# Rows and keys stored by channel, a reordered VectorE list and a later decode softmax in a one-layer hybrid decoder step

## The chip, the cores and the metric

The kernel runs on one core of one Trainium2 chip. The metric is the device time of one execution in microseconds (us). Five engines work in parallel and meet at semaphores: TensorE (PE, matrix products and transposes), VectorE (DVE), ScalarE (ACT), GpSimd (POOL), and SyncE (SP), which here only issues DMA transfers. A wait on a semaphore stops the engine that waits, with everything queued behind it.

## The reference

One layer of a decoder, for a prompt of 512 tokens and 8 single-token samples. A combined projection feeds two mixers, and their gated outputs go through one output projection.

```python
q_a, k_a, v_a, z_a, qkv_b, z_b, beta_in, a_in = split_projection(rmsnorm(yp, g_pre[l]), w_in[l])
q_a, k_a = partial_rope(q_a, pos_p), partial_rope(k_a, pos_p)
o_a = dilated_attention_prompt(q_a, k_a, v_a)          # samples: over 3 x 128 cached keys + own key
o_b, conv_new, s_new = deltanet_branch(qkv_b, conv0, s0, ...)   # conv width 4, SiLU, delta rule
yp = output_sublayer(yp, o_a, z_a, o_b, z_b, w_out[l], g_post[l])
# also returned: the rotated keys, the values and the last three pre-convolution rows,
# of prompt and samples, and the delta states
```

Mixer A is windowed attention with 8 heads of 128; mixer B is a gated delta rule with 8 heads, behind a causal convolution of its queries, keys and values. The new keys, values and convolution rows are outputs, token by token in the reference's layout.

## The kernel before

Activations lie with channels on the 128 partitions and tokens in the free dimension: 512 prompt tokens and 8 sample tokens, 520 columns. A projection tile makes 128 output channels of all tokens. Each fp32 product is split into three products of rounded parts (`h_hi*w_hi`, `h_lo*w_hi`, `h_hi*w_lo`), lines 553 to 555. A tile takes 2 halves of the tokens times 4 quarters of the contraction, so 8 segments of 12 matmuls.

The 64 input tiles are worked head by head, 8 tiles (stages j = 0 to 7) for each of 8 heads: key, value and query of mixer B, gate of B, query, key and value of A, gate of A. Head 0 is written out, heads 1 to 7 are one loop per engine. Everything else (convolution, delta rule, attention, decoding) is written as Python generators; each engine calls `step(work)` once after (TensorE) or before (the others) each segment. So a head has 64 steps, and step n is stage n // 8, segment n % 8. `idle(n)` in a generator lets n steps pass. Within a step the generators of the list run in the order of the list. This order is fixed when the program is built, and each engine works through its own list strictly in that order; only semaphores tie the lists together. An "eighth" is one step, an eighth of a tile.

Between the steps stands the work that feeds the projection: ScalarE copies a loaded weight quarter to `w_hi` (L954) at even segments and copies out a finished half tile (L981) at segments 0 and 4. VectorE makes `w_lo` of quarters 0 and 2 (L1364), GpSimd that of quarters 1 and 3 (L1858). SP reloads a quarter when its `w_lo` is made.

What touches the change, by generator:

- `own_b`: on VectorE the convolution of key (steps 10, 11), value (16, 17) and query (24, 25) of mixer B: L1521, three L1523, the sample columns L1528 and L1531, the clamp L1534; then the product with the sigmoid (`kv_silu`, L1543, steps 14 and 22). ScalarE makes the sigmoid in three passes over 520 columns (L970, L972, L974). On TensorE three transposes of the last 11 columns (L702), which ScalarE copies to `rows` (L1178) and stores.
- `mix_b`: step 24 transposes keys, values and the decay (L715, L718, L722); VectorE builds the decay mask `b_D` (L1554, L1555, step 25) and the scaled key tiles (L1563 to L1567, step 26); ScalarE exponentiates the mask (L1215); TensorE transposes the scaled keys (L727, step 27).
- `own_a`: rope of query and key on VectorE (L1460 to L1462), transposes of keys (L650 to L652, step 53) and values (L657, L658, step 59) on TensorE, their copies `ktok`, `vtok`, `qkrow`, `vrow` on ScalarE, and the stores.
- `attn_decode` of the head before: 3 x 8 dot products of cached keys with the sample query (L1718, steps 7 to 15, query broadcast into `qb`), their transposes on TensorE (L851, L854, step 17), a first group of five small VectorE instructions (L1727 to L1731), the exponentials on ScalarE (L1269), a second group of six (L1735 to L1740), and the transposes of the weights (L858, L860, step 22).

The conditions under which a half tile may be overwritten stand in `guard` on ScalarE.

Of the kernel before, what the change touches and what calls it, by code (L numbers as in the profile page):

```python
# [171 lines left out]
def build(nc, x_prompt, x_sample, cache_k, cache_v, state_conv, state_delta, g_pre, w_in, w_ba, conv_w, a_log, dt_bias,  # L172
          onorm_w, w_out, g_post, c_ident, c_upper, c_causal, c_levels, c_lnmask, c_rope,
          y_p, y_s, wk_p, wv_p, cv_p, st_p, wk_s, wv_s, cv_s, st_s):
    kp_v = wk_p[0, 0].rearrange("(c p) h d -> p c h d", p=P)
    vp_v = wv_p[0, 0].rearrange("(c p) h d -> p c h d", p=P)
    scratch_q = nc.dram_tensor("scratch_q", (NH, NB * HD), F32, kind="Internal").ap()
    scratch_g = nc.dram_tensor("scratch_g", (KT, P, TP), F32, kind="Internal").ap()

    with ExitStack() as ctx:  # L180
# [26 lines left out]
        ktok = mem[:, 15 * TP:16 * TP].rearrange("p (c d) -> p c d", c=NC)  # L207
# [40 lines left out]
        rows = rb[:, 0:P]  # L248
# [3 lines left out]
        qkrow = rb[0:NB, 5 * P:7 * P].rearrange("p (n t) -> p n t", n=2)  # L252
        vrow = rb[0:NB, 7 * P:8 * P]
# [57 lines left out]
        def mx(n):  # L311
# [10 lines left out]
            "q_swap q_ok k_swap k_ok k_T ktok_ok k_out v_T vtok_ok v_out row_out qrow_out scores negmax expd "  # L322
# [4 lines left out]
            "zero_cols cw_ok crow_ps crow_ok crow_out conv_ok conv_sig kv_silu q_silu "  # L327
# [29 lines left out]
        def _(sp):  # L357
# [37 lines left out]
            sp.dma_start(cv_s[0, :, 0:2, :], state_conv[0, :, 1:3, :]).then_inc(s["S_out"], 16)  # L395
# [35 lines left out]
            def attn_rows(h):  # L431
# [9 lines left out]
                sp.dma_start(qb[:], scratch_q[h].partition_broadcast(P)).then_inc(s["qb_in"], 16)  # L441
# [37 lines left out]
            stretch(0, [attn_rows(0), delta_decode(0)])  # L479
# [3 lines left out]
            stretch(h, [rows_out(h - 1), attn_decode(h - 1), attn_rows(h), delta_decode(h), early_rows()], last=True)  # L483

            def late_rows():
# [32 lines left out]
            sp.wait_ge(s["h_lo_ok"], H_READY + KT + 2)  # L518
            for c in range(NC):
# [22 lines left out]
        def _(pe):  # L542
# [99 lines left out]
            def own_a(h):  # L642

                yield from idle(53)
                pe.wait_ge(s["k_ok"], h + 1)
# [3 lines left out]
                for c in range(NC):  # L649
                    pe.transpose(MD[:, 0, c * P:(c + 1) * P], xk[:, c * P:(c + 1) * P], ident[:])  # L650
# [1330 lines left out]
```

## Time and profile before

| | us |
|---|---|
| median of three runs | 1336.98 |
| lowest, highest | 1335.55, 1337.41 |
| the profiled execution | 1335.67 |
| its span, first to last instruction | 1333.8 |
| TensorE busy | 1255.9 (94%) |
| VectorE busy | 768.1 (58%) |
| ScalarE busy | 543.2 (41%) |
| GpSimd busy | 288.6 (22%) |

The granted TensorE clock is 0.988 of full speed in the mean. Busy time is the union of an engine's instructions. The timelines name the line, the operation, output tile <- input tiles and the count of merged instructions; a bracket gives the idle time just before and the instruction that ended it. The stretches shown below belong to one pass of the head loop, which begins on TensorE at 433.88 us and ends at 566.16 us; the other passes repeat it.

### The profile page before, as it was taken

Reading aid. Unit: us, or ns where it says so; the run is one execution under the profiler, and the core shown is the slowest. Engines: PE = TensorE matmul, PEld = TensorE weight load, DVE = VectorE, ACT = ScalarE, POOL = GpSimd, SP = SyncE. Lnnn points to the kernel's source line nnn. Section 1 sums busy time; section 2 is a strip of 40 time slices with the busy share of each in tenths; the row PEclk is TensorE's granted clock in tenths of the full one; section 3 lists DMA queues with packets and bytes.
Section 4 is the critical chain, followed back from the end, with each engine's and each line's share of the span. In section 5 each row is a group of like instructions: output and inputs, shape, how many; then the busy total and the mean of one; then the engine's idle time right before and its main releaser. Section 6 shows DMA issues by size and latency. Waiting matters only on the chain. (4 is left out here: it accounts for less than half of the span.)

```text
span 1333.8 us, 28478 instructions
## 1 busy us (share of the span) xinstructions
PE 1255.9 (94%) x10094; PEld 1208.7 (91%) x10094; DVE 768.1 (58%) x1872; ACT 543.2 (41%) x1472; POOL 288.6 (22%) x271
## 2 busy tenths in 40 slices
PE   4999998999999999999999999999999998899997
PEld 4989998999899989998999899989998997889996
DVE  6465377537653775376537753765377555474445
ACT  6353344434443444334433443344334544412210
POOL 1123212321232123112321231123212311122220
PEclk9999999999999999999999999999999998999999
DMA  7231434143424342434243424342434254312253
GB/s 227 90 96 50 145 108 140 61 142 101 130 66 140 98 135 66 138 103 129 64 140 100 133 66 138 105 127 65 138 100 150 66 184 130 110 64 94 94 190 129
DMA packets 82707, 151.90 MB, mean 114 GB/s; under 512 B 8793, under 2 KB 27330, under 8 KB 81026
## 3 DMA queue, kind: packets, MB, share of 16 engines
q1 hardware_dynamic: 72222, 144.87, 33.7%
q10 hardware_dynamic: 10384, 5.50, 1.6%
q8 instruction: 86, 1.41, 0.4%
q14 instruction: 15, 0.12, 0.0%
HBM read 132.20 MB, written 17.27 MB: 112 GB/s over the span
## 5 line engine op out<-in xcount | busy, mean ns | idle before, releaser
L553 PE MATMUL PJ<-h_hi,w_hi 128*128 128x264 f32 (+1 forms) x2432 | 722.4, 297 | 7.7 <-ACT memx L981 7.6
L554 PE MATMUL PJ<-h_lo,w_hi 128*128 128x264 f32 (+1 forms) x2432 | 688.2, 283 | 0.0
L555 PE MATMUL PJ<-h_hi,w_lo 128*128 128x264 f32 (+1 forms) x2432 | 686.6, 282 | 0.0
L553 PEld LDWEIGHTS PJ<-h_hi,w_hi 128*128 128x128 f32 x2432 | 461.0, 190 | 25.5 <-issue 12.4
L554 PEld LDWEIGHTS PJ<-h_lo,w_hi 128*128 128x128 f32 x2432 | 461.0, 190 | 2.8 <-issue 1.7
L555 PEld LDWEIGHTS PJ<-h_hi,w_lo 128*128 128x128 f32 x2432 | 459.2, 189 | 0.0
L1858 POOL TENSOR_TENSOR w_lo<-w_raw,w_hi 128x512 fp32r<-128x512 f32 x160 | 210.3, 1314 | 897.4 <-ACT w_hi L954 897.4
L954 ACT ACTIVATE w_hi<-w_raw 128x512 fp32r<-128x512 f32 x320 | 197.6, 624 | 103.2 <-PE PJ L555 84.1
L1364 DVE TENSOR_TENSOR w_lo<-w_raw,w_hi 128x512 fp32r<-128x512 f32 x160 | 114.0, 718 | 117.1 <-ACT w_hi L954 113.4
L981 ACT ACTIVATE memx<-PJ 128x264 f32<-128x264 f32 (+2 forms) x130 | 49.2, 380 | 68.4 <-PE PJ L555 57.0
L1223 ACT ACTIVATE mem<-MX 128x256 f32<-128x256 f32 x48 | 18.4, 384 | 116.1 <-PE MX L755 115.5
L1601 DVE TENSOR_TENSOR mem<-mem,MX 128x256 f32<-128x256 f32 (+1 forms) x48 | 18.9, 395 | 75.2 <-PE MX L774 75.2
L1523 DVE SCALAR_TENSOR_TENSOR memx<-memx,cw 128x512 f32<-128x512 f32 x72 | 60.4, 839 | 1.7
L887 PE MATMUL PJ<-h_hi,w_hi 128*128 128x256 f32 (+1 forms) x160 | 50.2, 314 | 7.9 <-DVE h_lo L1767 4.9
L1718 DVE CUSTOM_DVE_ANT_0 kv<-kv,qb 128x128 f32<-128x128 f32 x192 | 51.2, 323 | 0.0
L1907 POOL TENSOR_TENSOR mem<-mem,levels 128x256 f32<-128x256 f32 x48 | 38.8, 809 | 49.8 <-DVE mem L1576 22.0
L888 PE MATMUL PJ<-h_lo,w_hi 128*128 128x256 f32 (+1 forms) x160 | 47.2, 295 | 0.0
L889 PE MATMUL PJ<-h_hi,w_lo 128*128 128x256 f32 (+1 forms) x160 | 47.0, 294 | 0.0
L1801 DVE COPY memx<-PJ 128x256 f32<-128x256 f32 (+1 forms) x24 | 10.3, 428 | 63.0 <-PE PJ L555 61.8
L774 PE MATMUL MX<-mem 128*128 128x64 f32 x352 | 45.0, 269 | 0.0
L774 PEld LDWEIGHTS MX<-mem 128*128 128x128 f32 x352 | 43.1, 192 | 0.0
L1284 ACT ACTIVATE kv<-kv,pT 128x128 f32<-128x128 f32 x128 | 40.4, 389 | 4.5 <-issue 4.5
(317 smaller groups left out, 1618.4 us busy)
## 6 DMA issues: line engine op xcount, KB each, us to landing
w_raw<-in_w_in SPq DMA_DIRECT2D x256, 256.0 KB, 2.6
w_raw<-in_w_out SPq DMA_DIRECT2D x64, 256.0 KB, 2.8
kv<-in_cache_win_k SPq DMA_DIRECT2D x24, 512.0 KB, 3.5
kv<-in_cache_win_v SPq DMA_DIRECT2D x16, 512.0 KB, 3.5
mem<-in_x_prompt SPq DMA_DIRECT2D x4, 1024.0 KB, 10.1
S<-in_state_delta SPq DMA_DIRECT2D x8, 512.0 KB, 3.4
out<-S SPq DMA_DIRECT2D x8, 512.0 KB, 3.8
out<-mem ACTq DMA_DIRECT2D x16, 256.0 KB, 3.2
```

Source lines behind the costliest of these rows:

```text
L553: pe.matmul(out, wh, h_hi[:, k, tok], start=k == 0, stop=False)
L554: pe.matmul(out, wh, h_lo[:, k, tok], start=False, stop=False)
L555: last = pe.matmul(out, wl, h_hi[:, k, tok], start=False, stop=k == KT - 1)
L774: last = pe.matmul(blocks(mx(3)[:, c, :], n, c // 2), b_U[:, c, :], blocks(b_Y[:, c % 2, :], n, c // 2), start=True, stop=True)
L887: pe.matmul(out, wh, h_hi[:, k, tok], start=start and i == 0, stop=False)
L888: pe.matmul(out, wh, h_lo[:, k, tok], start=False, stop=False)
L954: act.activation(w_hi[:, par, 4 * q:4 * q + 4, :], w_raw[:, q, :, :], ACT.Copy).then_inc(s["w_hi_ok"], 1)
L981: act.activation(dst[:, o:o + WIDTH[half]], PJ[0:n, bank(T, half), 0:WIDTH[half]], ACT.Copy).then_inc(s["proj_sb"], 1)
L1364: dve.tensor_tensor(w_lo[:, par, 4 * q:4 * q + 4, :], w_raw[:, q, :, :], w_hi[:, par, 4 * q:4 * q + 4, :].bitcast(F32), ALU.subtract).then ...
L1523: link(dve.scalar_tensor_tensor(acc[:, 0:TP], xq[:, i:i + TP], w[:, 24 + i:25 + i], acc[:, 0:TP], ALU.mult, ALU.add))
L1718: last = dve.tensor_tensor_reduce(out=x, in0=x, in1=qb[:, b * HD:(b + 1) * HD], scale=1.0, scalar=0.0, op0=ALU.mult, op1=ALU.add, accum_ou ...
L1858: pool.tensor_tensor(w_lo[:, par, 4 * q:4 * q + 4, :], w_raw[:, q, :, :], w_hi[:, par, 4 * q:4 * q + 4, :].bitcast(F32), ALU.subtract).the ...
```

## The change

Four things are changed.

1. Keys, values and convolution rows are stored as they lie, by channel: `k_new[h]` from `xk` (128 x 520), `v_new[h]` from `xv`, `c_new[h, j]` from the last 11 columns of `xq` (128 x 11). The transposes of keys and convolution rows, those of the sample columns, the ScalarE copies `ktok`, `qkrow`, `vrow`, `rows`, and ScalarE's stores go. The prompt values are still transposed for the attention, one step later (60). The stores are issued by SP: convolution rows at steps 9, 17, 25, the sample query at 46, keys at 53, values at 58. What read the transposes' completion now waits for a store: the next copy-out of a convolution tile waits for `crow_out`. The rearrangement to the reference's layout is done by views outside the device program.
2. The sample query goes to `scratch_q` as (channel, sample), so `qb` holds it with the samples innermost: a dot product reads its 128 query values 8 elements (32 bytes) apart.
3. In the head loop VectorE's list has `mix_b` ahead of `own_b`.
4. In the head loop the decode softmax begins two steps later on TensorE, VectorE and ScalarE (`late=2`); the waits behind it are shortened so that the value sums stay at their steps.

```diff
@@ SP
+            def conv_out(h):
+                yield from idle(9)
+                for j in range(3):
+                    sp.wait_ge(s["proj_sb"], 16 * h + (2 * j + 4))
+                    sp.dma_start(c_new[h, j], xq[:, TP:3 + TT]).then_inc(s["crow_out"], 16)
+                    yield from idle(8)
+
+            def attn_out(h):
+                yield from idle(46)
+                sp.wait_ge(s["q_ok"], h + 1)
+                sp.dma_start(scratch_q[h], xa[:, TP:TT]).then_inc(s["qrow_out"], 16)
+                yield from idle(7)
+                sp.wait_ge(s["k_ok"], h + 1)
+                sp.dma_start(k_new[h], xk).then_inc(s["k_out"], 16)
+                yield from idle(5)
+                sp.wait_ge(s["proj_sb"], 16 * h + 16)
+                sp.dma_start(v_new[h], xv).then_inc(s["v_out"], 16)
...
-                stretch(h, [rows_out(h - 1), attn_decode(h - 1), attn_rows(h), delta_decode(h)])
+                stretch(h, [rows_out(h - 1), attn_decode(h - 1), conv_out(h), attn_out(h), attn_rows(h), delta_decode(h)])
@@ TensorE
-                yield from idle(53)
-                pe.wait_ge(s["k_ok"], h + 1)
-                pe.wait_ge(s["d_add"], 2 * h + 2)
+                yield from idle(60)
+                pe.wait_ge(s["proj_sb"], 16 * h + 16)
...
-                for c in range(NC):
-                    pe.transpose(MD[:, 0, c * P:(c + 1) * P], xk[:, c * P:(c + 1) * P], ident[:])
-                pe.transpose(MD[0:NB, 1, 0:P], xa[:, TP:TT], ident[:])
-                pe.transpose(MD[0:NB, 1, P:2 * P], xk[:, TP:TT], ident[:]).then_inc(s["k_T"], 1)
...
-            def own_b(h):
-                for j in range(3):
...
-                    pe.transpose(MD[0:11, 1, 0:P], xq[:, 3 + TP - 3:3 + TT], ident[:]).then_inc(s["crow_ps"], 1)
...
-                stretch(h, [tail_a(h - 1), attn_decode(h - 1, sums=28), own_b(h), own_a(h), mix_b(h), mix_q(h),
+                stretch(h, [tail_a(h - 1), attn_decode(h - 1, late=2, sums=26), own_a(h), mix_b(h), mix_q(h),
@@ ScalarE, guard
-                    act.wait_ge(s["crow_ps"], 3 * h + n)
+                    act.wait_ge(s["crow_out"], 16 * (3 * h + n))
@@ ScalarE, own_a and own_b: copies to ktok, qkrow, vrow, rows and six stores removed
...
@@ VectorE
+                q = qb[:].rearrange("p (d b) -> p b d", b=NB)
...
-                        last = dve.tensor_tensor_reduce(out=x, in0=x, in1=qb[:, b * HD:(b + 1) * HD], scale=1.0,
+                        last = dve.tensor_tensor_reduce(out=x, in0=x, in1=q[:, b, :], scale=1.0,
...
-                yield
-                yield
+                yield from idle(2 + late)
...
-                stretch(h, [tail_a(h - 1), attn_decode(h - 1, sums=(24, 4, 3)), own_b(h), own_a(h), mix_b(h), mix_q(h),
+                stretch(h, [tail_a(h - 1), attn_decode(h - 1, late=2, sums=(22, 4, 3)), mix_b(h), own_b(h), own_a(h), mix_q(h),
```

VectorE's list at stage 2 of the loop, before. `memx` is the buffer of the convolution, `ds` the small decode values; the first row is `w_lo` of quarter 0, L1534 ends the value convolution, L1543 makes the values.

```order
L1364 TENSOR_TENSOR w_lo<-w_raw,w_hi 128x512
L1727 TENSOR_REDUCE ds<-MD 8x1
...
L1531 SCALAR_TENSOR_TENSOR memx<-memx,cw 128x8
...
L1534 TENSOR_SCALAR memx<-memx 128x520
L1735 TENSOR_SCALAR ds<-ds 8x1
...
L1740 TENSOR_SCALAR rb<-rb,ds 8x384
...
L1543 TENSOR_TENSOR memx<-memx 128x520
```

The same place now (L1325 is the `w_lo` line, L1495 the clamp, L1506 the values).

```order
L1495 TENSOR_SCALAR memx<-memx 128x520
L1690 TENSOR_REDUCE ds<-MD 8x1
...
L1325 TENSOR_TENSOR w_lo<-w_raw,w_hi 128x512
L1698 TENSOR_SCALAR ds<-ds 8x1
...
L1703 TENSOR_SCALAR rb<-rb,ds 8x384
...
L1506 TENSOR_TENSOR memx<-memx 128x520
```

The first small group has moved from ahead of the clamp to behind it, the second from ahead of the `w_lo` of quarter 2 to between it and the values.

VectorE's list at stage 3, before: the rest of the query convolution (L1523 to L1534), then the mask (L1554, L1555), then the scaled keys (L1563).

```order
L1364 TENSOR_TENSOR w_lo<-w_raw,w_hi 128x512
L1523 SCALAR_TENSOR_TENSOR memx<-memx,cw 128x512
...
L1534 TENSOR_SCALAR memx<-memx 128x520
L1554 TENSOR_TENSOR mem<-MX,hg 128x512
...
L1555 SCALAR_TENSOR_TENSOR mem<-mem,causal 128x512
L1559 TENSOR_TENSOR sk<-sk,hg 128x4
...
L1563 TENSOR_TENSOR mem<-MX,sk 128x512
```

The same place now.

```order
L1325 TENSOR_TENSOR w_lo<-w_raw,w_hi 128x512
L1517 TENSOR_TENSOR mem<-MX,hg 128x512
...
L1518 SCALAR_TENSOR_TENSOR mem<-mem,causal 128x512
L1484 SCALAR_TENSOR_TENSOR memx<-memx,cw 128x512
...
L1495 TENSOR_SCALAR memx<-memx 128x520
L1522 TENSOR_TENSOR sk<-sk,hg 128x4
...
L1526 TENSOR_TENSOR mem<-MX,sk 128x512
```

The mask has moved ahead of the rest of the convolution; the scaled keys stand behind both, as before.

TensorE's list at step 53 of the loop, before: key transposes between a segment and the delta rule.

```order
L555 MATMUL PJ<-h_hi,w_lo 128x264
L650 MATMUL MD<-ident,memx 128x128 x4
L651 MATMUL MD<-ident,memx 8x128
L652 MATMUL MD<-ident,memx 8x128
L781 MATMUL MX<-small,mem 128x128
```

In the changed program the three middle rows are gone, and the segment is followed by the delta rule's product at once.

## Rows read from the trace of the kernel before

**Rows 1.** Waits of TensorE, whole run: who waited for whom, total us, times, longest.

```profile
PE MX L727 <- DVE mem L1563: 19.6, 8, 2.6
...
PE MD L854 <- DVE sc L1718: 5.9, 7, 0.8
...
PE MD L858 <- DVE rb L1740: 4.4, 7, 0.6
```

**Rows 2.** Timeline of TensorE around the key transposes: start us, us, line, tiles, count.

```profile
546.43 0.60 PE L650 MATMUL MD<-ident,memx 128*128 128x128 f32 x4
...
547.08 0.39 PE L781 MATMUL MX<-small,mem 128*128 128x128 f32 x2
```

**Rows 3.** Timeline of TensorE, stage 3 of one head; idle time before in brackets.

```profile
478.26 0.60 PE L715 MATMUL MX<-ident,memx 128*128 128x128 f32 x4
...
486.51 0.66 PE L727 MATMUL MX<-ident,mem 128*128 128x128 f32 x4 [2.42 <-DVE mem L1563]
```

**Rows 4.** Timeline of VectorE, stages 2 and 3 of the same head.

```profile
469.06 0.54 DVE L1727 TENSOR_REDUCE ds<-MD 8x1 f32<-8x384 f32 x1
...
470.25 0.73 DVE L1523 SCALAR_TENSOR_TENSOR memx<-memx,cw 128x512 f32<-128x512 f32 x1
...
471.81 1.27 DVE L1531 SCALAR_TENSOR_TENSOR memx<-memx,cw 128x8 f32<-128x8 f32 x1
...
473.46 0.13 DVE L1735 TENSOR_SCALAR ds<-ds 8x1 f32<-8x1 f32 x1
...
474.32 0.40 DVE L1740 TENSOR_SCALAR rb<-rb,ds 8x384 f32<-8x384 f32 x1
...
476.02 0.69 DVE L1364 TENSOR_TENSOR w_lo<-w_raw,w_hi 128x512 fp32r<-128x512 f32 x1 [1.30 <-ACT w_hi L954]
...
476.63 0.69 DVE L1543 TENSOR_TENSOR memx<-memx 128x520 f32<-128x520 f32 x1
...
480.59 0.69 DVE L1364 TENSOR_TENSOR w_lo<-w_raw,w_hi 128x512 fp32r<-128x512 f32 x1 [1.03 <-ACT w_hi L954]
...
484.17 0.68 DVE L1554 TENSOR_TENSOR mem<-MX,hg 128x512 f32<-128x512 f32 x1
...
485.76 0.69 DVE L1563 TENSOR_TENSOR mem<-MX,sk 128x512 f32<-128x512 f32 x1
```

**Rows 5.** Timeline of ScalarE, the same stages.

```profile
470.42 0.57 ACT L1269 ACTIVATE rb<-MD,ds 8x384 f32<-8x384 f32 x1 [1.64 <-DVE ds L1731]
...
471.08 0.61 ACT L954 ACTIVATE w_hi<-w_raw 128x512 fp32r<-128x512 f32 x1
...
475.08 0.38 ACT L981 ACTIVATE memx<-PJ 128x256 f32<-128x256 f32 x1
...
476.49 0.63 ACT L954 ACTIVATE w_hi<-w_raw 128x512 fp32r<-128x512 f32 x1
...
485.61 1.28 ACT L1215 ACTIVATE mem<-mem,lnrk 128x128 f32<-128x128 f32 x4 [2.55 <-DVE mem L1555]
...
486.80 0.61 ACT L954 ACTIVATE w_hi<-w_raw 128x512 fp32r<-128x512 f32 x1
```

**Rows 6.** Timeline of GpSimd, the same stages.

```profile
471.77 1.28 POOL L1858 TENSOR_TENSOR w_lo<-w_raw,w_hi 128x512 fp32r<-128x512 f32 x1 [6.02 <-ACT w_hi L954]
...
477.20 1.29 POOL L1858 TENSOR_TENSOR w_lo<-w_raw,w_hi 128x512 fp32r<-128x512 f32 x1 [3.98 <-ACT w_hi L954]
...
487.49 1.29 POOL L1858 TENSOR_TENSOR w_lo<-w_raw,w_hi 128x512 fp32r<-128x512 f32 x1 [9.00 <-ACT w_hi L954]
```

**Rows 7.** VectorE groups by form: busy us, mean ns, idle before and its end.

```profile
L1488 DVE SCALAR_TENSOR_TENSOR mem<-MX,memr 128x512 f32<-128x512 f32 x8 | 5.5, 690 | 0.9
...
L1588 DVE TENSOR_TENSOR mem<-mem,MX 128x128 f32<-128x128 f32 x16 | 3.9, 285 | 0.1
```

**Rows 8.** Line 1583 alone: duration ns as minimum, median, maximum.

```profile
L1583 DVE TENSOR_TENSOR mem<-mem x16: 279/464/654, 99.9 to 1028.8; 128x128 f32<-128x128 f32 x16
```

**Rows 9.** DMA issues: tiles, queue, count, KB each, median us to landing.

```profile
memr<-memx ACTq DMA_DIRECT2D x32, 32.5 KB, 2.1
```

More of the change, by code:

```diff
@@ L518, in _ @@
             sp.wait_ge(s["h_lo_ok"], H_READY + KT + 2)
+            sp.wait_ge(s["k_out"], 16 * NH)
             for c in range(NC):
@@ L690, in tail_a @@
                 last.then_inc(s["attn_ps"], 1)
-            def own_b(h):
-                for j in range(3):
-                    yield from idle((11, 7, 8)[j])
-                    pe.wait_ge(s["proj_sb"], 16 * h + (2 * j + 4))
-                    if j == 0 and (not isinstance(h, int) or h > 0):
-                        pe.wait_ge(s["vtok_ok"], 2 * h)
-                        pe.wait_ge(s["crow_ok"], 3 * h)
-                    elif j > 0:
-                        pe.wait_ge(s["crow_ok"], 3 * h + j)
-                    pe.transpose(MD[0:11, 1, 0:P], xq[:, 3 + TP - 3:3 + TT], ident[:]).then_inc(s["crow_ps"], 1)
             def mix_b(h):
@@ L845, in delta_decode, with attn_decode @@
                               stop=True).then_inc(s["d_outer"], 1)
-            def attn_decode(hh, sums=12):
-                yield from idle(17)
-                pe.wait_ge(s["vtok_ok"], 2 * hh + 2)
+            def attn_decode(hh, late=0, sums=12):
+                yield from idle(17 + late)
+                pe.wait_ge(s["vtok_ok"], hh + 1)
                 pe.wait_ge(s["qkp"], hh + 1)
@@ L1171, in own_b @@
             def own_b(h):
-                for j, m in enumerate((1, 2, 0)):
-                    yield from idle((11, 4, 5)[j])
-                    act.wait_ge(s["crow_ps"], 3 * h + j + 1)
-                    if j > 0 or not isinstance(h, int) or h > 0:
-                        act.wait_ge(s["crow_out"], 32 * (3 * h + j))
-                    act.activation(rows, MD[0:11, 1, 0:P], ACT.Copy).then_inc(s["crow_ok"], 1)
-                    yield
+                for j in range(3):
+                    yield from idle((12, 5, 6)[j])
                     act.wait_ge(s["conv_ok"], 3 * h + j + 1)
@@ L1261, in delta_decode, with attn_decode @@
                     s["d_rows_ok"], 1)
-            def attn_decode(hh, lag=0, gap=0):
-                yield from idle(18)
-                act.wait_ge(s["row_out"], 16 * hh + 16)
-                act.wait_ge(s["qrow_out"], 16 * hh + 16)
-                act.wait_ge(s["v_out"], 32 * hh + 32)
+            def attn_decode(hh, late=0, lag=0, gap=0):
+                yield from idle(18 + late)
                 act.wait_ge(s["sc_max"], hh + 1)
```

93 lines of the change are left out of this document (34 added, 59 removed).

## The prediction, made before the changed kernel had run

> **What bounds the kernel now.** I read first the page's busy table and slices (in the profile section above): TensorE is busy 94% of the span, so its own instructions and its waits are the time. Then its waits over the whole run [rows 1]: inside the head loop it waits in each head 2.45 us at the transposes of the scaled keys (L727, 19.6 us over 8 heads) for VectorE's L1563, and 0.84 and 0.62 us at the two decode places (L854 and L858, 5.9 and 4.4 us over 7 heads). Then the timelines of one head around these places. TensorE starts the key transposes L715 at 478.26 without a wait, and idles 2.42 us before L727, which starts at 486.51 [rows 3]. Ahead of that VectorE works through convolutions, dot products and small decode values with 1.30 and 1.03 us of idle time, both for ScalarE [rows 4], so in this stretch VectorE's list, with ScalarE's replies, sets the time; in the rest of the head TensorE's list does. A TensorE saving counts only in the rest; in the stretch only what moves L727 counts.
>
> **Transposes removed.** The six of the key block take from 546.43 to 547.08, 0.108 us each [rows 2]. Ten go in each head. Seven (four of keys, the two 8-column ones beside them, the one of the sample values) stand where TensorE is never ahead: 7 x 0.108 = 0.76 us a head, 6.1 us over 8 heads. The other three, of the convolution rows, stand in or just before the stretch that ends in the 2.42 us wait. They let TensorE come earlier to a wait and give nothing. The ScalarE copies and stores that go were waited for by nobody on the path.
>
> **Decode two steps later, on TensorE.** The waits at L854 and L858 go (1.46 us a head), since the dot products and weights are then long ready. But the next thing TensorE meets is L715, and then L727. It reaches L715 about 1.5 to 1.7 us earlier, at some 476.6, and what counts is when VectorE has the values (L1543) and the scaled keys.
>
> **The same on VectorE.** I follow its list from the clamp of the value convolution, which ends where L1735 starts, 473.46 [rows 4].
> - The first small group, 469.06 to 470.25, 1.19 us, now stands behind the clamp: 1.19 us earlier. One instruction of 8 columns before it took 1.27 us, because a GpSimd subtraction ran from 471.77 to 473.05 [rows 4, 6]. That subtraction follows a `w_hi` that ScalarE made late, at 471.08, behind the decode exponential [rows 5]. Now the `w_hi` is made at once, and the block of some 1.04 us falls on the dot products instead; I count it as kept. The clamp ends at about 472.3.
> - ScalarE: from 473.46 to its `w_hi` of quarter 3 at 476.49 are 3.03 us of sigmoid passes and copies [rows 4, 5]. The decode exponential, 470.42 to 471.08, 0.66 us, is now inside this series. So that `w_hi` starts at 472.3 + 3.03 + 0.66 = 476.0, and the `w_lo` of quarter 2 on VectorE (before at 476.02, 2.56 us after the clamp) at 472.3 + 2.56 + 0.66 = 475.5. It takes 0.61 us to the next start [rows 4].
> - The second small group, 473.46 to 474.72, 1.26 us, stood in time in which VectorE then idled 1.30 us [rows 4]. Now it stands behind the `w_lo`, in front of the values: 476.1 to 477.4. GpSimd's subtraction starts 0.71 us after the `w_hi` (477.20 after 476.49), so at 476.7, and holds until 478.0 [rows 5, 6]. An instruction with two SBUF inputs, as L1543, stands still while it runs. The values then end at about 478.65 (before 477.32), and L715 starts at 478.7 in place of 478.26: 0.45 us later, up to 0.95 if a small instruction is caught first, and nothing if none is. I take 0.5.
> - The copy of the transposed weights now stands before ScalarE's next `w_hi`: 0.1 us.
>
> The Trainium skill ("SBUF — State Buffer", Who interferes with whom) says that a VectorE instruction with two SBUF inputs and a GpSimd instruction that reads SBUF exclude each other for the whole instruction. By that rule, the trace agrees: 1.27 us for an 8-column instruction beside a 1.28 us subtraction.
>
> **The mask ahead of the query convolution.** L1563 stands behind both as before, so the reordering brings it forward by nothing. What it does is bring ScalarE forward: its mask exponentials start at 485.61, its `w_hi` follows at 486.80 and GpSimd's subtraction at 487.49, after L727 [rows 3, 5, 6]. With the mask first (484.17 to the scaled keys' small scales, 1.33 us), the exponentials start 1.94 us after VectorE's `w_lo` and the subtraction 1.88 us after that, so 3.8 us behind the `w_lo`. The convolution's rest, 481.20 to 484.17, 2.97 us [rows 4], then runs from 1.94 to 4.9 us behind it. The subtraction falls into its last third and blocks it. Price: about what the block at 471.81 cost, 1.04 us, less what is in flight: 0.95. Bounds: 0 (it misses) and 1.29 (its whole length).
>
> **Strided query.** The dot products read one input at a 32-byte step. No row shows that. The nearest are instructions of 128 elements at an 8-byte step, 279 ns at the least [rows 8] and 285 ns in the mean [rows 7], no more than the length suggests; by these I take 0. The upper bound is a second element time: (690 - 285) / 384 = 1.05 ns [rows 7], so 0.13 us for each of 24 dot products a head.
>
> **Stores.** The 44-byte pieces of the convolution rows must land before ScalarE's next copy-out (475.08 in stage 2 [rows 5]). SP issues them after the `w_lo` of quarter 0, made at about 470, and a 32.5 KB transfer lands in 2.1 us [rows 9]. Nearly 3 us of cover remain, so 0. The cost if that cover is gone is a rival. Keys, values and query have whole stages of cover, as has the weight reload behind SP's waits.
>
> **Sum.** L727 moves by 0.5 + 0.1 + 0.95 = +1.55 us in each of the 7 loop heads: +10.9. Less 6.1: +4.8 us on the profiled execution's 1335.67, which is 1340.5. That execution is 1.3 us under the median of the runs, so I predict 1342.
>
> **Rival 1, the lists gain (faster).** GpSimd's new blocks miss the convolution and the values. Then L1543 ends at 478.0 and L727 does not move: 0.1 x 7 - 6.1 = -5.4, about 1331.5. If the block of 1.04 us that stands there now falls into idle time too, L727 comes about 1.1 us earlier: -7.7 - 6.1, 1323. For it speaks that TensorE's ten instructions and two waits surely go; against it that VectorE's second small group leaves an idle place for a busy one.
>
> **Rival 2, the dot products slow down (slower).** At 0.13 us each, the 16 of the second and third group stand in the stretch: 2.1 us, of which the first eight are half hidden by a wait for ScalarE. About 1.1 us a head remain, +7.7: 1350. It decides from some 0.05 us a dot product on. The Trainium skill ("Advanced Engine Details and Errata", Memory Cachelines) says that SBUF has 16-byte lines and that an access pattern which meets a new line at each element pays a penalty. Our 32-byte step does, the 8-byte step of rows 8 does not, so the trace neither confirms nor excludes it; by the rule the result would be this rival's, without it my forecast's.
>
> **Rival 3, a late store.** If a `c_new` store takes over 5 us, ScalarE's copy-out at stage 2 waits, and each us goes straight into the same chain: +7 us per us, some 1350.
>
> **Numbers.** Forecast (the blocks fall as worked out, the step is free): 0.37. Rival 1: 0.36, spread over 1323 to 1334; rival 2: 0.23; rival 3: 0.04. This measurement can tell about 0.2%, 2.7 us, from no change. The forecast gives 0.29 slower and 0.08 same, rival 1 gives 0.34 faster and 0.02 same, the rest is slower: faster 0.34, same 0.10, slower 0.56. Range: from the lower part of rival 1 to rival 2, 1325 to 1352; the forecast's own is 1338 to 1346.
>
> **What would show it.** TensorE: no wait at the two decode places; a new one of about 2 us before the value and key transposes (now L710), for VectorE's L1506; and one of over 3 us at the scaled keys (now L722). VectorE: the dot product's mean stays as it was (0.13 us more if rival 2 holds); an instruction of the query convolution lengthened by about 1 us in most heads; the values ending 1.2 to 1.4 us after they do now, counted from the attention product before. ScalarE: no wait for a store at its copy-outs. If the wait at the scaled keys is no longer than 2.5 us and the new one is under 0.5 us, rival 1 is right and I am wrong in the order of VectorE's list.

## The result and the profile after

| | before | after |
|---|---|---|
| time, median of runs on one chip | 1336.26 us (4 runs) | 1353.45 us (4 runs) |
| profiled execution: time, span | 1335.67, 1333.8 | 1353.65, 1351.8 |
| TensorE busy, instructions | 1255.9 us, 10094 | 1261.5 us, 10014 |
| VectorE busy | 768.1 us | 796.6 us |
| mean granted clock of TensorE | 0.988 | 0.977 |

The ratio is 1.0126, with a 95% interval of 1.0105 to 1.0147: slower by 17 us. The forecast was 1342 us with a range of 1325 to 1352, so the time lies just above the range.

TensorE has 80 transposes less and is busy 5.6 us longer. The page's row of the granted clock (a digit for each fortieth of the span) says where that comes from. In the kernel before it has one 8, behind the heads; after, five of the eight heads have one:

```profile
PEclk9999999999899999998999899989998998989999
```

The waits of TensorE over the whole run answer to [rows 1]:

```profile
PE MX L722 <- DVE mem L1526: 19.0, 8, 2.8
...
PE MD L853 <- DVE rb L1703: 12.7, 7, 1.8
PE PJ L568 <- ACT memx L976: 10.4, 8, 1.6
PE MX L797 <- DVE mem L1591: 5.6, 8, 0.7
...
PE MD L849 <- DVE sc L1682: 4.5, 7, 0.7
```

L722 (L727 before) waits as long as it did. The second decode place, L853, was to lose its wait of 0.62 us and has one of 1.8; the first, L849, went from 5.9 to 4.5 us in all. The projection's L568 waits for a PSUM half that ScalarE has not yet copied out.

TensorE in the head of [rows 3] (start, length of the group, idle time before it in brackets):

```profile
473.97 0.49 PE L849 MATMUL MD<-ident,sc 128*8 128x128 f32 x3 [0.72 <-DVE sc L1682]
...
481.83 0.39 PE L568 MATMUL PJ<-h_hi,w_hi 128*128 128x256 f32 x1 [1.57 <-ACT memx L976]
...
485.34 0.38 PE L853 MATMUL MD<-dg,ones 8*128 8x8 f32 x2 [1.81 <-DVE rb L1703]
...
485.95 0.66 PE L710 MATMUL MX<-ident,memx 128*128 128x128 f32 x4
486.44 0.85 PE L713 MATMUL MX<-ident,memx 128*128 128x128 f32 x4
487.09 1.06 PE L717 MATMUL MX<-ident,hg 128*128 128x128 f32 x4
...
495.32 0.66 PE L722 MATMUL MX<-ident,mem 128*128 128x128 f32 x4 [2.01 <-DVE mem L1526]
```

Three groups of four equal transposes take 0.66, 0.85 and 1.06 us: the clock falls under them. The same in stretches (length; busy time and instructions of TensorE, its weight loads, VectorE, ScalarE, GpSimd; granted clock, DMA share, GB/s):

```profile
484.00:486.00 2.00, 0.62 (x6) 0.54 (x6) 1.93 (x5) 0.66 (x2) 0.70 (x1) 1.00 0.41 142
486.00:488.00 2.00, 2.00 (x13) 2.00 (x14) 1.17 (x2) 1.36 (x10) 0.00 (x0) 0.66 0.39 120
488.00:490.00 2.00, 2.00 (x11) 2.00 (x11) 1.54 (x3) 0.79 (x4) 0.00 (x0) 0.50 0.00 0
490.00:492.00 2.00, 2.00 (x19) 2.00 (x18) 1.93 (x4) 1.52 (x5) 0.00 (x0) 0.98 0.75 262
```

With TensorE full in all of the last three, 2 us at the lower level (0.50, 1.2 GHz) hold 11 instructions and at the upper one (2.4 GHz) 19. I call such a stretch a dip. In the kernel before, two heads with the same wait at L727, 2.43 and 2.42 us, differ in just this:

```profile
352.00:354.00 2.00, 1.54 (x9) 1.54 (x10) 1.60 (x3) 1.97 (x6) 0.56 (x1) 0.71 0.03 8
354.00:356.00 2.00, 2.00 (x11) 2.00 (x11) 0.00 (x0) 1.89 (x5) 0.73 (x1) 0.50 0.05 16
...
486.00:488.00 2.00, 1.49 (x13) 1.50 (x14) 1.65 (x3) 1.97 (x7) 0.51 (x1) 1.00 0.03 8
488.00:490.00 2.00, 2.00 (x19) 2.00 (x18) 0.00 (x0) 1.89 (x4) 0.78 (x1) 1.00 0.02 7
```

VectorE's dot products, whole run, by form (busy us, mean ns), after and then before:

```profile
L1682 DVE CUSTOM_DVE_ANT_0 kv<-kv,qb 128x128 f32<-128x128 f32 x192 | 77.9, 466 | 0.0
```

```profile
L1718 DVE CUSTOM_DVE_ANT_0 kv<-kv,qb 128x128 f32<-128x128 f32 x192 | 51.2, 323 | 0.0
```

VectorE's list around the new waits (timeline, same head, start and length):

```profile
469.69 1.82 DVE L1506 TENSOR_TENSOR memx<-memx 128x520 f32<-128x520 f32 x1
471.43 1.51 DVE L1682 CUSTOM_DVE_ANT_0 kv<-kv,qb 128x128 f32<-128x128 f32 x1
...
482.34 0.69 DVE L1325 TENSOR_TENSOR w_lo<-w_raw,w_hi 128x512 fp32r<-128x512 f32 x1 [2.25 <-ACT w_hi L949]
...
483.48 1.22 DVE L1701 TENSOR_TENSOR ds<-ds 8x1 f32<-8x1 f32 x1
...
484.88 0.40 DVE L1703 TENSOR_SCALAR rb<-rb,ds 8x384 f32<-8x384 f32 x1
...
492.19 1.47 DVE L1492 SCALAR_TENSOR_TENSOR memx<-cw,memx 128x8 f32<-128x8 f32 x2
```

GpSimd's subtractions beside them:

```profile
469.47 3.19 POOL L1819 TENSOR_TENSOR w_lo<-w_raw,w_hi 128x512 fp32r<-128x512 f32 x2 [10.48 <-ACT w_hi L949]
...
483.43 1.27 POOL L1819 TENSOR_TENSOR w_lo<-w_raw,w_hi 128x512 fp32r<-128x512 f32 x1 [10.38 <-ACT w_hi L949]
492.36 1.29 POOL L1819 TENSOR_TENSOR w_lo<-w_raw,w_hi 128x512 fp32r<-128x512 f32 x1 [7.66 <-ACT w_hi L949]
```

Each lengthened instruction (1.82, 1.51, 1.22 us, and 1.47 us for two that took 0.49 before) stands beside one of them. ScalarE has the decode exponential ahead of its copy-out:

```profile
480.38 0.57 ACT L1230 ACTIVATE rb<-MD,ds 8x384 f32<-8x384 f32 x1
...
481.40 0.38 ACT L976 ACTIVATE memx<-PJ 128x256 f32<-128x256 f32 x1 [0.27 <-DMA out<-memx]
```

### The profile page after: what moved, and what is told of

The parts are those of the page before. It is cut to its first block and busy times, and to the rows that moved or that the text cites. A ratio compares the mean times of both kernels' runs of the same rounds, so it can differ in the third digit from the quotient of the medians.

```text
span 1351.8 us, 28094 instructions
## 1 busy us (share of the span) xinstructions
PE 1261.5 (93%) x10014; PEld 1214.5 (90%) x10014; DVE 796.6 (59%) x1872; ACT 528.0 (39%) x1424; POOL 292.3 (22%) x271
## 3 DMA queue, kind: packets, MB, share of 16 engines
q10 hardware_dynamic: 1024, 1.07, 0.3%
## 5 line engine op out<-in xcount | busy, mean ns | idle before, releaser
L568 PE MATMUL PJ<-h_hi,w_hi 128*128 128x264 f32 (+1 forms) x2432 | 726.3, 299 | 10.6 <-ACT memx L976 10.4
L568 PEld LDWEIGHTS PJ<-h_hi,w_hi 128*128 128x128 f32 x2432 | 465.5, 191 | 28.2 <-issue 12.1
L1819 POOL TENSOR_TENSOR w_lo<-w_raw,w_hi 128x512 fp32r<-128x512 f32 x160 | 214.6, 1343 | 899.7 <-ACT w_hi L949 899.7
L1325 DVE TENSOR_TENSOR w_lo<-w_raw,w_hi 128x512 fp32r<-128x512 f32 x160 | 113.2, 713 | 121.8 <-ACT w_hi L949 116.7
L1682 DVE CUSTOM_DVE_ANT_0 kv<-kv,qb 128x128 f32<-128x128 f32 x192 | 77.9, 466 | 0.0
L965 ACT ACTIVATE memx<-memx 128x520 f32<-128x520 f32 x32 | 20.3, 636 | 138.5 <-DVE memx L1495 138.5
L1868 POOL TENSOR_TENSOR mem<-mem,levels 128x256 f32<-128x256 f32 x48 | 35.7, 744 | 58.2 <-DVE mem L1539 30.5
## 6 DMA issues: line engine op xcount, KB each, us to landing
mem<-in_x_prompt SPq DMA_DIRECT2D x4, 1024.0 KB, 10.2
```

Source lines behind the costliest of these rows:

```text
L568: pe.matmul(out, wh, h_hi[:, k, tok], start=k == 0, stop=False)
L1325: dve.tensor_tensor(w_lo[:, par, 4 * q:4 * q + 4, :], w_raw[:, q, :, :], w_hi[:, par, 4 * q:4 * q + 4, :].bitcast(F32), ALU.subtract).then ...
L1682: last = dve.tensor_tensor_reduce(out=x, in0=x, in1=q[:, b, :], scale=1.0, scalar=0.0, op0=ALU.mult, op1=ALU.add, accum_out=sc[:, n, b:b + 1])
L1819: pool.tensor_tensor(w_lo[:, par, 4 * q:4 * q + 4, :], w_raw[:, q, :, :], w_hi[:, par, 4 * q:4 * q + 4, :].bitcast(F32), ALU.subtract).the ...
```

## The account of a head

One account carries all that follows. Over seven heads (from the first head's key transposes, L710 or L715, to the last head's) I take three numbers from each trace: TensorE's waits of 0.2 us and more for which the trace names what ended them, summed; the clock lost, which is (1 - granted clock) x length, summed over stretches of 2 us; and the rest, which is the work at full clock. "None" has the stores alone (e4), S adds the 32-byte step of the query, O the new order of VectorE's lists, L the later decode waits; the changed kernel is S+O+L. Ratios are to the kernel before on the same chip, with their intervals in the section of each run.

| kernel | ratio | 7 heads, us | waits | clock lost (dips) | rest | lost in the whole span: traced; all runs, median (range) |
|---|---|---|---|---|---|---|
| before | 1 | 928.6 | 35.2 | 5.1 (3) | 888.3 | 16.0; 17.3 (10.6 to 26.8) |
| none, e4 | 0.9971 | 927.0 | 36.2 | 10.2 (6) | 880.6 | 22.7; 20.0 (18.6 to 25.3) |
| L, e5 | 0.9978 | 928.1 | 35.3 | 10.2 (6) | 882.6 | 20.0; 24.7 (20.0 to 30.7) |
| S, e6 | 1.0004 | 933.6 | 44.4 | 8.5 (5) | 880.7 | 22.8; 21.4 (16.0 to 22.8) |
| O, e7 | 0.9973 | 926.9 | 41.9 | 8.5 (5) | 876.5 | 21.3; 22.0 (20.0 to 24.0) |
| O+L, e1 | 1.0081 | 938.0 | 46.2 | 15.3 (7, two of them double) | 876.5 | 29.6; 28.2 (26.9 to 36.4) |
| S+L, e3 | 1.0084 | 940.9 | 46.0 | 12.1 (7, and the start of one more) | 882.8 | 29.6; 22.9 (20.2 to 29.6) |
| S+O, e2 | 1.0169 | 952.2 | 46.2 | 34.2 (14, six of them double) | 871.8 | 48.9; 46.9 (40.5 to 48.9) |
| S+O+L, after | 1.0126 | 946.7 | 49.6 | 18.8 (11) | 878.3 | 31.1; 31.8 (29.7 to 35.2) |
| e4 with a right query, e9 | 0.9974 | 925.7 | 36.5 | 8.5 (5) | 880.7 | 26.7; 21.3 (18.6 to 26.7) |
| e9, L722 later, e10 | 0.9776 | 902.9 | 18.6 | 0 (0) | 884.3 | 7.8; 7.8 (7.8 to 17.0) |
| after, L722 later, e11 | 0.9906 | 920.3 | 33.9 | 6.8 (4) | 879.6 | 14.5; 16.5 (14.5 to 22.5) |
| before, L727 later, e12 | 0.9832 | 910.1 | 15.6 | 0 (0) | 894.5 | 7.9; 13.1 (7.9 to 14.5) |

The rest is not exact: where a dip falls into a wait its loss is counted though nothing is lost, which makes the rest of e2 small; and idle time whose end the trace does not explain is in it (3.3 us in e12). A simple dip loses 1.7 us of work at full clock (18.8 / 11, 5.1 / 3). From before to after: +14.4 us of waits, +13.7 of clock, -10.0 of rest, together the +18.1 us of the seven heads. Of the -10.0 the transposes make 7.6; the other 2.4 are not explained.

The counts of dips are those of one execution of each kernel. The last column shows how far that carries: it is (1 - mean granted clock) x span, which every run has on record. Over 76 runs of the kernel before, the clock lost was 10.6 to 26.8 us. Its traced execution lost 16.0 us, of which 5.1 in the seven heads; outside them the traces of e4 to e9 lose 10 to 18 us. So other executions of the same kernel had from about no dip in the heads to five or more. From before to after the median rises by 14.5 us, much as the traces say. A difference of one to three dips between two traces says nothing of the kernels.

Not all that is lost reaches the time. Among those 76 runs the time rises by 0.67 us for each us of clock lost (a straight line through the runs, with its own level for each chip).

## The experiments

### One part undone at a time: e1, e2, e3

e1, the changed kernel with neighbouring elements of the query (the dot products take other values):

```
-                q = qb[:].rearrange("p (d b) -> p b d", b=NB)
+                q = qb[:].rearrange("p (b d) -> p b d", b=NB)
```

> The changed kernel, but each dot product reads 128 neighbouring elements of the query instead of every eighth; the query still lies by channel, so the dot products take other values. Theory S (the 32-byte step is most of the loss): the dot products fall from 466 ns in the mean back to 323, VectorE's busy time from 797 us to about 770, the gate product leaves TensorE's wait at L722 1.0 us a head earlier and the clock dips after L853 go with the shorter block: 1339 to 1343 us. Theory L (the decode waits, which now stand two eighths later and pile up with L722, are the loss, and the clock with them): the dot products speed up as well, but L853 and L568 stay at 1.5 us and more a head and the granted clock still dips: 1347 to 1351 us.

Measured 1346.2 us, ratio 1.0081 (1.0054 to 1.0108). VectorE's busy time falls to 773.5 us, yet L722's wait rises:

```profile
PE MX L722 <- DVE mem L1526: 26.2, 8, 3.6
...
PE MD L853 <- DVE rb L1703: 12.7, 7, 1.8
PE PJ L568 <- ACT memx L976: 5.8, 8, 1.1
```

Theory L has the waits right, and its range begins 0.8 us above the time: without the step L853 stands at 1.8 us and dips stay. By the ratios some 6 us come back, about half of what theory S wanted.

e2, the changed kernel with the decode waits where they were:

```
-attn_decode(h - 1, late=2, sums=26)       # TensorE; ScalarE lag=12, VectorE (22, 4, 3)
+attn_decode(h - 1, sums=28)               # TensorE; ScalarE lag=14, VectorE (24, 4, 3)
```

> The changed kernel with the attention decode's waits back at their places of before (late=0, sums 28, 14 and 24). Theory L: L853 falls from 1.8 us a wait to 0.7 (as L858 before), L568 loses its second wait, the clock stays at 1.00 from 485 to 490 us: 1340 to 1345 us. Theory S: with slow dot products the earlier waits only grow (L849 at or above 1.2 us a head, where it is 0.7 now), so nothing is won: 1350 to 1358 us.

Measured 1361.0 us, ratio 1.0169 (1.0130 to 1.0208; one of the four runs took 1352.8): slower still than before, as theory S had it, and with its median beyond that range. L849 waits 16.3 us in 7 times (2.4 at most), L853 no more. Against the changed kernel the waits fall by 3.4 us and the clock lost rises by 15.4: behind each L722 wait of 3.5 us the lower level stays twice as long.

```profile
496.00:498.00 2.00, 0.26 (x1) 0.26 (x2) 1.90 (x7) 0.64 (x1) 0.07 (x1) 0.74 0.38 101
498.00:500.00 2.00, 2.00 (x11) 2.00 (x11) 0.88 (x2) 1.05 (x2) 0.00 (x0) 0.50 0.08 30
500.00:502.00 2.00, 2.00 (x11) 2.00 (x11) 0.69 (x1) 1.89 (x5) 0.00 (x0) 0.50 0.03 8
502.00:504.00 2.00, 2.00 (x12) 2.00 (x12) 0.00 (x0) 0.13 (x1) 1.27 (x1) 0.55 0.33 123
```

e3, the changed kernel with VectorE's lists in the old order:

```
-... mix_b(h), own_b(h), own_a(h), mix_q(h),
+... own_b(h), own_a(h), mix_b(h), mix_q(h),
```

> The changed kernel with VectorE's lists in the order of before (the convolution's generator ahead of mix_b). Theory S and theory L: little, since both orders issue the same work inside one eighth: within 2 us of the changed kernel (1351 to 1356 us), L722 some 0.3 us a head longer. Rival O (the order is a part of the loss, since the query convolution behind mix_b delays what waits for it): 1345 to 1350 us.

Measured 1347.6 us, ratio 1.0084 (1.0059 to 1.0108): rival O. L722's wait is 15.0 us in place of 19.0, and some four dips fewer are in this trace (in the median run 8.9 us less clock is lost).

### The stores alone and each part alone: e4 to e7

e4 has all three edits above. e5 has those of e1 and e3, e6 those of e2 and e3, e7 those of e1 and e2.

> The stores alone: contiguous query reads (other values for the dot products), decode waits and list order of before. If the seven transposes a head and the copy-outs that went are worth what the sum of the prediction took for them (6.1 us) and the new stores cost nothing, 1328 to 1332 us. If the stores themselves cost (late landing at ScalarE's copy-outs, value copy late), 1336 to 1345 us, with a wait for a DMA at the copy-outs in the trace.

Measured 1332.7 us, ratio 0.9971 (0.9956 to 0.9986). The stores cost nothing, but of the work that went, 888.3 - 880.6 = 7.7 us, only 3 to 4 us reach the time. The waits at the decode places and at L722 are 2.5 us longer in all, and L568's has gone to L797. The rest of the gain went to the clock: 6 dips for 3 in the traces, and in the median run 20.0 us lost for 16.0 on the same chip.

```profile
PE MX L722 <- DVE mem L1526: 20.6, 8, 2.8
...
PE MD L849 <- DVE sc L1682: 7.3, 7, 1.1
PE MX L797 <- DVE mem L1591: 5.6, 8, 0.7
...
PE MD L853 <- DVE rb L1703: 4.5, 7, 0.6
```

> The stores with the decode waits two eighths later, and neither the 32-byte step (contiguous reads, other values for the dot products) nor the new list order. Against the stores alone (e4, 1332.7 us). Theory W (each wait is paid as it stands, the clock only where a new wait comes): L849 goes (1.05 us a head won), L853 rises from 0.65 to 1.8 and L568 gets its 0.6: +0.7 us a head, 1337 to 1339 us. Theory C (a second dip of the granted clock, some 1.7 us, comes with L853's wait of 1.8 us in nearly every head): +2.4 us a head, 1347 to 1351 us. Since the kernel with the new list order and the late waits (e1) shows 1346.2 us, theory C is bounded by it unless the order gains.

Measured 1336.0 us, ratio 0.9978 (0.9955 to 1.0001). Theory W is the nearer, and the time is 1 us under its range. L853 waits 1.8 us as in the changed kernel, but L722 waits 1.0 to 1.6 us in six of seven heads where it had 2.54. What shortens this wait is the dip. In those six heads the clock falls behind L853 already, so TensorE comes late to a wait that VectorE ends; in the seventh it falls only at L722, and there the wait is 2.63 us. Two of the heads, TensorE:

```profile
477.86 0.38 PE L853 MATMUL MD<-dg,ones 8*128 8x8 f32 x2 [1.82 <-DVE rb L1703]
...
487.12 0.66 PE L722 MATMUL MX<-ident,mem 128*128 128x128 f32 x4 [1.25 <-DVE mem L1526]
```

```profile
742.94 0.38 PE L853 MATMUL MD<-dg,ones 8*128 8x8 f32 x2 [1.81 <-DVE rb L1703]
...
751.94 0.90 PE L722 MATMUL MX<-ident,mem 128*128 128x128 f32 x3 [2.63 <-DVE mem L1526]
```

From L853 to L722 are 9.26 us with the dip and 9.00 without: ahead of a wait for VectorE a dip costs 0.26 us of its 1.7. The traced execution (1332.2 us) is one of the fastest of ten and lost as little clock as any of them, so the account of e5 is some 4 us too small.

> The stores with the dot products at the 32-byte step, decode waits and list order of before. Theory W: L849 rises from 1.05 to 2.3 us a head (nine dot products of 0.14 us later), L722 from 2.55 to about 2.6 with the old list order (the gate product is itself late by 1.1 us): +1.3 to +2.4 us a head, 1342 to 1349 us. Theory C: two dips a head in place of one, 1.7 us each, on top: 1354 to 1361 us.

Measured 1339.6 us, ratio 1.0004 (0.9989 to 1.0018): theory W again, below its range. Against e4 waits rise by 8.2 us, and dips do not, though L849 now waits 2.3 us in every head.

> The stores with VectorE's new list order (mix_b's steps ahead of the query convolution), contiguous reads (other values for the dot products) and decode waits of before. Theory O (the order delays the scaled keys: what GpSimd blocks for, and the convolution instruction now ahead of them in an eighth, come 0.9 us later, as L722 shows between the changed kernel and its twin in the old order): L722 3.4 us a head where it is 2.55: 1338 to 1341 us. If the order is free by itself and only bad with the other two: 1332 to 1334 us.

Measured 1335.3 us, ratio 0.9973 (0.9957 to 0.9988), between the two ranges in time; the ratio is that of e4 to 0.0002, so the order is free by itself within what this can tell. The mechanism of theory O is there (L722 waits 3.5 us for 2.55, +5.7 us of waits in all), but the account gives it back in the clock (-1.7) and the rest (-4.1), in part because dips here begin while TensorE still waits.

Added up, the three parts cost 0.0007 + 0.0033 + 0.0002 = 0.4% over e4, 5.6 us; together they cost 1.55%, some 21 us. So the loss is not in one part. Each pair costs 1.1% or more over e4. In the account the waits do add up: -0.9, +8.2 and +5.7 us for L, S and O are 13.0, and together they are 13.4. What does not add up is the clock: 0, -1.7 and -1.7 us alone, +8.6 together. The median runs say the same more weakly, 4.7, 1.4 and 2.0 us alone and 11.8 together, so clock is the excess that can be named, and a part of it stays open.

### A right query: e8, e9

e8 is e4 with the query turned by its store:

```
-                sp.dma_start(scratch_q[h], xa[:, TP:TT]) ...
+                sp.dma_start(scratch_q[h].rearrange("(b d) -> d b", b=NB), xa[:, TP:TT], ...
```

> Stores by channel, waits and list order of before, and the query turned by its own store: 1,024 elements of 4 bytes each written sample by sample, so that the dot products read contiguous elements of the right values. It tells whether the gain of the stores can be had with a proper query. If the small elements only lengthen the transfer's landing (it is waited for long before it is needed): 1331 to 1335 us, the dot products at 323 ns. If 1,024 elements load the queue so that row loads come late: 1336 to 1345 us with a wait for a DMA in a projection's chain.

Measured 1384.9 us, ratio 1.0352 (1.0329 to 1.0375), worse than either theory. TensorE waits 35.8 us in all at L776, which is not among the waits of e4. The transfer that comes late is none of the weights. ScalarE's queue issues the two small transfers of the key's rope (L1119, L1120, 32.5 KB) right behind the store; VectorE's rope (L1421) waits for them, and the delta rule's L1579, for which TensorE waits, stands behind it in VectorE's list.

```profile
556.66 1.32 SPq L449 DMA_DIRECT2D scratch_q<-memx  x1
...
558.41 0.62 ACTq L1120 DMA_DIRECT2D memr<-memx  x1
...
570.76 0.69 DVE L1421 TENSOR_TENSOR memx<-memx,memr 32x520 f32<-32x520 f32 x1 [6.95 <-DMA memr<-memx]
...
573.29 0.35 DVE L1579 SCALAR_TENSOR_TENSOR small<-small,hg,MX 128x128 f32<-128x128 f32 x1
...
573.69 0.80 PE L776 MATMUL MX<-small,mem 128*128 128x128 f32 x2 [5.67 <-DVE small L1579]
```

VectorE goes on 12.3 us after L1120 was issued; in e4 L1120 lands in 2.0 us in the median and L1421 does not wait. Over the run VectorE waits 46.9 us there. Issuing the store is not slower: 0.92 us in the median, against 0.79 in e4.

e9 turns it as before, with one transpose of 8 columns:

```
+                pe.transpose(MD[0:NB, 1, 0:P], xa[:, TP:TT], ident[:]).then_inc(s["q_T"], 1)
...
+                act.activation(qrow, MD[0:NB, 1, 0:P], ACT.Copy).then_inc(s["qrow_ok"], 1)
```

> Stores by channel, waits and list order of before, and the query turned as before: one transpose of its 8 sample columns on TensorE (0.1 us), one ScalarE copy, one store of 8 rows. All outputs and the dot products as in the kernel before. Against the stores alone with unturned query (e4, 0.997 of before): the same within 0.2%, 1331 to 1335 us, dot products at 323 ns. If ScalarE's small copy or the added wait of TensorE on the 8 columns costs more than its 0.3 us a head: 1336 to 1339 us.

Measured 1332.6 us, ratio 0.9974 (0.9957 to 0.9991), as expected.

### The long wait taken away: e10, e11, e12

Each gives TensorE's transposes of the scaled keys two eighths more and the product behind them one:

```
-                yield from idle(3)
+                yield from idle(5)
                 pe.wait_ge(s["mix_tok"], 3 * h + 1)
...
-                yield from idle(2)
+                yield
                 pe.wait_ge(s["mix_tok"], 3 * h + 3)
...
-                yield from idle(2)
+                yield
                 pe.wait_ge(s["mix_A"], 2 * h + 1)
```

> The kernel of e9 with the key transposes (L722 of the changed kernel) two eighths later on TensorE and the next product one eighth later, so that projection matmuls stand where TensorE now waits 2.55 us a head. Theory C (a long wait also brings a dip of the granted clock of about 1.7 us to nearly every head): 2.55 of wait and 1.7 of clock go in each of eight heads, -4.2 a head, some 1300 to 1308 us, and the granted clock is 1.00 in the heads. Theory W (the wait alone is the price, the dips come with something else): -2.5 a head, 1312 to 1316 us, dips stay. Rival: the wait only moves to the next link of the mixer's chain (L728, L733, L750): 1328 to 1334 us.

Measured 1305.6 us, ratio 0.9776 (0.9753 to 0.9799). Theory C: 27.0 us less than e9 on the same chip, for a wait of 20.5 in all. That wait is gone and its successors (L731, L736) wait 0.2 us at most. The granted clock's row is free of dips up to the tail:

```profile
PEclk9999999999999999999999999999999999899999
```

> The changed kernel with the same two eighths given to L722 and nothing else. If the dips of the changed kernel hang on the sum of waits at L568, L853 and L722, then L722's wait (2.05 to 2.7 us a head) and one of two dips a head go: 1353 - 8 x (2.4 + 1.7) = about 1320 us (1315 to 1328). If the dip that follows L853 is what counts and L722's is only a wait: 1334 to 1338 us. If the scaled keys' lateness is passed on down the mixer's chain: 1345 us or more.

Measured 1323.0 us, ratio 0.9906 (0.9886 to 0.9926), as the first case. The changed kernel keeps its waits at L568 and L853 and four dips.

> The kernel before with the same two eighths given to its L727. It prices the clock in the kernel before: three of its seven looped heads show a dip, all after L727's wait. Theory C: 2.4 us of wait in eight heads and three or four dips of 1.7 us go: 1336 - 19.6 - 6 = about 1310 us (1308 to 1314), and the stores (e10) are then worth another 5 to 8 us. Theory W: 1316 us. Rival (the wait moves on): 1330 us or more.

Measured 1313.5 us, ratio 0.9832 (0.9808 to 0.9856). Theory C: no dip is left in the trace, and the gain is 22.7 us on the same chip for a wait of 19.6. The stores are now worth 0.9776 / 0.9832, 7.6 us (by the two intervals give or take some 4), which fits the 7.7 us of work that e4 could not show. One run of e10 (1308.2 us, 17.0 lost) and four of e12 lost more clock than their traces. Where is not on record, but it need not be in the heads: the trace of e16 below lost 15.6 us with no dip in them.

### Work added far from the wait: e13, e14, e15

The kernel of e9 with 4, 8 or 16 transposes a head more, ahead of the value transposes:

```
+                for c in range(4):
+                    pe.transpose(MD[:, 0, c % NC * P:(c % NC + 1) * P], xv[:, c % NC * P:(c % NC + 1) * P], ident[:])
```

> The kernel of e9 with 4 transposes a head more ahead of the value transposes (their output is written over at once), 0.43 us a head away from L722's wait. Theory P (each wait of over 2.4 us brings its dip): 8 x 0.43 = 3.5 us on top of e9's 1332.6: 1336 us, 6 to 7 dips in seven heads. Theory F (a dip hangs on where in time the wait falls): the number of dips changes to anything from 0 to 7, 1.7 us each: 1325 to 1338 us, and the trace's seven heads are its fixed part plus waits plus 1.7 us a dip.

> As e13 with 8 transposes a head more, 0.87 us, about what the changed kernel's stores took away. Theory P: 1332.6 + 7 = 1339.5 us with 6 to 7 dips. Theory F: about 3 dips in seven heads, as in the kernel before, whose heads are as long: 1333 to 1337 us, so that TensorE work added costs little of its own time.

> As e13 with 16 transposes a head more, 1.73 us. Theory P: 1332.6 + 14 = 1346.5 us with 6 to 7 dips. Theory F: another number of dips, and 1338 to 1346 us.

| | time | ratio | wait of 2.5 us, 7 heads | dips | rest |
|---|---|---|---|---|---|
| e9 | 1332.6 | 0.9974 | 17.9 | 5 | 880.7 |
| e13, +4 | 1334.3 | 0.9987 (0.9971 to 1.0004) | 17.9 | 5 | 883.4 |
| e14, +8 | 1342.8 | 1.0058 (1.0034 to 1.0082) | 17.9 | 3 | 891.7 |
| e15, +16 | 1344.5 | 1.0058 (1.0036 to 1.0079) | 17.9 | 2 | 895.2 |

The wait is the same to a tenth of a us, and of the seven waits of each trace 5, 5, 3 and 2 bring a dip. Theory P wanted 6 to 7 in each, so the wait's length alone does not decide. That the number hangs on the added work, as theory F has it, is not shown: the four kernels lost 21.3, 22.7, 18.8 and 18.8 us in the median with ranges that overlap, the trace of e9 has the lowest clock of its twelve runs and that of e15 the highest of its nine. In time, e14 lies above both theories and e15 inside theory F's range, 2 us under theory P. The rest grew by 11.0 and 14.5 us where the transposes alone make 6.1 and 12.1. In e14 TensorE has 3.1 us of idle time at L567 that nothing in the trace releases, which before it has not; why stays open.

### The next wait: e16

```
-                stretch(h, [tail_a(h - 1), attn_decode(h - 1, sums=28), ...
+                stretch(h, [tail_a(h - 1), attn_decode(h - 1, late=1, sums=27), ...
```

> The kernel of e10 with the decode's TensorE steps one eighth later (late=1, sums=27 on TensorE alone; in e10 TensorE waits 1.05 us a head for the last dot product and 0.7 us for VectorE's small group). If the wait is only covered by projection work: 1.05 us in seven heads, 1298 us. If the chain behind it (maximum, exponential, small group) is late by the same eighth, the second wait rises by what the first one loses, or blocks a w_lo behind it: 1304 to 1310 us.

Measured 1302.1 us, ratio 0.9741 (0.9719 to 0.9764), about half of what the first case wanted; its interval overlaps that of e10. The waits at L852 (7.3 us) are gone and those at L856 are down from 5.0 to 2.8; L567 waits 1.7 us more (2.9) and L713 has 1.2. It is the fastest version, 35 us under the kernel before.

## Why the prediction was wrong, point by point

The step that failed is the sum's term for the stretch up to L722, "+1.55 us in each of the 7 loop heads". In the head shown it is +3.89 us, counted from the attention product (33.61 us after 461.71, before 29.72 after 456.79). TensorE's waits in it are 0.72 + 1.57 + 1.81 + 2.01 = 6.11 us, and were 0.84 + 0.62 + 2.42 = 3.88: +2.23. The clock loses 1.71 us in it and lost nothing: together +3.94. The first was mis-sized, the second had no term. Point by point:

- **Transposes removed.** Right in size: seven heads have 7.7 us less work (the ten transposes of each at 0.108 us make 7.6), and e10 against e12 fits it in the time. That three of the ten would give nothing does not hold once no wait follows them.
- **"The waits at L854 and L858 go."** This failed first. L849 keeps 0.72 us, since the dot products are later by their own slowness and by two blocks, and L853 has 1.81 us; L568 has 1.57 us that the prediction did not have at all. I worked out where VectorE's second small group ends (477.4 on the old time axis) and looked for its effect on the values alone; TensorE's own step for that group had moved to just ahead of it. The wait of 2 us that I had put at L710 stands one place earlier, and L710 follows without one.
- **VectorE's blocks.** The block of the small group (1.22 us, on L1701) and that of the query convolution (about 1 us, on L1492) came as worked out. I had not seen that two subtractions of GpSimd would run one behind the other, 3.19 us, and hold the key silu and a dot product (1.82 and 1.51 us).
- **Strided query.** I took 0 with 0.13 us as the upper bound. The mean rose by 0.143 us, 466 for 323 ns, blocks included; the median by 0.125, 408 for 283 ns, and e6 (404) against e4 (284), which differ in the step alone, give 0.12. This was rival 2. By the rule of the Trainium skill ("Advanced Engine Details and Errata", Memory Cachelines), an access pattern that meets a new line at each element pays a penalty; these medians agree. By itself it costs 0.33% (e6 against e4), 4.4 us, under the 7.7 of the rival.
- **L722.** I had +1.55, or 2.65 with rival 2, and a wait of over 3 us there; it is +3.89 with a wait of 2.01, since TensorE had spent the time in the two places before and at the lower clock.
- **Stores.** Right in size: ScalarE waits 0.6 us for them in the whole run, where I had none, and the cover was thin. The stores of 5.5 KB land in 3.4 us, where I took the 2.1 of a larger transfer.
- **What was missing.** Every price was taken at the full clock. The clock's part, +13.7 us in seven heads beside +14.4 of waits, had no term in the sum and no rival, although the kernel before showed three dips, each at L727's wait. Rival 2 gave 1350 by a sum that lacked this and counted more for the step than it costs, so that it came near was in part luck.

What is shown: the dips of the heads go when L722's wait goes, and more time goes than the wait (e10, e12); the three parts are cheap alone and dear together (e4 to e7); of equal waits some bring a dip and some do not (e5, e13 to e15, and the two heads of before). What is only argued: why a given wait brings one, and why the three together bring more. That a second wait in the same head gives the clock a second chance to fall fits e2 and the changed kernel, but e3 loses 12.1 us where e1 loses 15.3 with the same sum of waits, so no sum of waits gives it.

## What to carry to other kernels

A wait of TensorE can cost more than its length. Here waits of 1.8 to 3.5 us brought dips of 1.7 us in some heads and none in others, and a dip ahead of a second wait cost next to nothing. So split a head into waits, clock lost and rest, and look at the granted clock of all runs before reading a count of dips out of one trace. Before paying for less TensorE work, move the step that waits behind work that is ready; here three numbers in TensorE's program were worth 1.7 to 2.0%, and the stores showed their 7.6 us only then. And when a step is moved, follow it on the engine that consumes it too: what TensorE waits for there is now the last thing VectorE did.

## What the runs showed of the hardware

- Of seven waits of 2.42 to 2.78 us TensorE's clock fell to its lower level at 3 (before), 6 (e4), 5 (e9, e13), 3 (e14) and 2 (e15). Behind waits of 1.81 us, with one of 0.6 us shortly before, it fell in six of seven heads (e5).
- Behind waits of 3.5 us the clock fell once in five of the six heads of the account that have one (e7); where one of 2.3 us had come some 20 us before, it fell in all seven loop heads and stayed down twice as long (e2).
- The mean granted clock of one kernel differs from run to run: 0.980 to 0.992 in 76 runs of the kernel before, with 1331 to 1346 us.
- A dip ahead of a wait for another engine is nearly free: 9.26 against 9.00 us from L853 to L722 (e5).
- A dot product of 128 elements on VectorE takes 323 ns in the mean with neighbouring elements and 466 with one input at a 32-byte step, blocks included; the medians are 283 and 408 ns.
- Behind a store of 1,024 single elements of 4 bytes, a 32.5 KB transfer of another queue that otherwise lands in 2.0 us was waited for until 12.3 us after its issue (e8); eight such stores cost 3.8% against e4.
- 24 stores of 128 pieces of 44 bytes land in 3.4 us in the median, against 3.0 for 260 KB in rows.
